# Attention groups of two heads of each key head on halves of the array, with scale, mask and maximum in one operation

**Profile.** One profiled execution on the slowest core, in us unless ns is written; L12 is line 12 of the kernel. 1 busy time (PEld: TensorE's weight loads), 2 busy tenths in 40 slices (PEclk: granted clock), 3 DMA queues, 4 the chain that ended last, 5 costly groups with the idle time before them and its releaser, 6 DMA issues.

```text
span 1642.3 us, 23113 instructions
## 1 busy us (share of the span) xinstructions
PE 1575.9 (96%) x9394; PEld 1458.5 (89%) x9394; DVE 868.3 (53%) x1587; ACT 664.4 (40%) x1116; POOL 17.7 (1%) x39
## 2 busy tenths in 40 slices
PE   6999999999988999999999999999998899999997
PEld 2699989998866899989999998999896589999997
DVE  5365445326685665545346554533667656555433
ACT  2443334334445543434344333333452654443431
POOL 0000000001000000000000000000000000000000
PEclk8999999999999999999999999999999999999998
DMA  7744774346301533474353367534550053333431
GB/s 277 293 139 128 286 292 165 125 166 238 131 1 55 181 124 128 143 281 136 128 185 116 129 258 290 200 126 165 196 193 2 16 190 129 121 124 128 136 125 73
DMA packets 68730, 259.47 MB, mean 158 GB/s; under 512 B 9037, under 2 KB 10094, under 8 KB 68240
## 3 DMA queue, kind: packets, MB, share of 16 engines
q1 hardware_dynamic: 63344, 240.30, 41.7%
q0 software_dynamic: 3328, 15.60, 2.4%
q10 hardware_dynamic: 1952, 2.10, 0.5%
HBM read 251.42 MB, written 6.55 MB: 157 GB/s over the span
## 4 chain that ended last, share of the span: by engine, by line
PE 86%; DVE 9%; DMA 2%; ACT 2%; issue 1%; ACTq 0%; DVEq 0%
PE bank L539 25%; PE bank L541 25%; PE bank L540 25%; PE bank L548 3%; PE bank L886 1%; DVE x L1357 1%; DVE y L1355 1%; DVE h_lo L1296 1%; PE bank L848 1%; PE bank L599 1%; PE bank L771 1%; DMA w_raw<-w_gu 1%; DVE w_lo L1246 1%; PE bank L638 1%; DVE sb_s L1540 1%
## 5 line engine op out<-in xcount | busy, mean ns | idle before, releaser
L539 PE MATMUL bank<-h_hi,w_hi 128*128 128x386 f32 (+1 forms) x1760 | 604.2, 343 | 9.6 <-DVE h_lo L1296 6.8
L1246 DVE TENSOR_TENSOR w_lo<-w_raw,w_hi 128x1024 fp32r<-128x1024 f32 (+2 forms) x288 | 373.5, 1297 | 451.3 <-ACT w_hi L973 449.8
L541 PE MATMUL bank<-h_hi,w_lo 128*128 128x386 f32 (+1 forms) x1760 | 596.3, 339 | 0.0
L540 PE MATMUL bank<-h_lo,w_hi 128*128 128x386 f32 (+1 forms) x1760 | 595.8, 339 | 0.0
L973 ACT ACTIVATE w_hi<-w_raw 128x1024 fp32r<-128x1024 f32 (+2 forms) x288 | 321.2, 1116 | 430.6 <-DMA w_raw<-w_dn 190.0
L539 PEld LDWEIGHTS bank<-h_hi,w_hi 128*128 128x128 f32 x1760 | 332.0, 189 | 29.5 <-issue 14.4
L540 PEld LDWEIGHTS bank<-h_lo,w_hi 128*128 128x128 f32 x1760 | 332.8, 189 | 0.0
L541 PEld LDWEIGHTS bank<-h_hi,w_lo 128*128 128x128 f32 x1760 | 332.3, 189 | 0.0
L540 PE MATMUL bank<-hid_lo,w_hi 128*128 128x384 f32 x704 | 236.6, 336 | 0.0
L541 PE MATMUL bank<-hid_hi,w_lo 128*128 128x384 f32 x704 | 236.5, 336 | 0.0
L539 PE MATMUL bank<-hid_hi,w_hi 128*128 128x384 f32 x704 | 236.5, 336 | 0.0
(11 more groups left out here) (185 smaller groups left out, 989.9 us busy)
## 6 DMA issues: line engine op xcount, KB each, us to landing
w_raw<-w_gu SPq DMA_DIRECT2D x176, 512.0 KB, 3.5
w_m<-w_mod SPq DMA_DIRECT2D x144, 512.0 KB, 6.2
w_raw<-w_dn SPq DMA_DIRECT2D x64, 704.0 KB, 4.0
w_raw<-w_in SPq DMA_DIRECT2D x26, 512.0 KB, 3.7
w_raw<-w_out SPq DMA_DIRECT2D x16, 512.0 KB, 3.5
cst<-consts POOLq DMA_DIRECT2D x8, 688.0 KB, 8.8
spc<-spec POOLq DMA_DIRECT2D x8, 576.0 KB, 5.2
spec<-f_spec POOLq DMA_DIRECT2D x2, 1280.0 KB, 9.3
```

Of the source, the lines that this page charges most:

```text
L539: mm(out, w_hi[:, wn, c], rhs_hi, start=first, stop=False)
L540: mm(out, w_hi[:, wn, c], rhs_lo, start=False, stop=False)
L541: return mm(out, w_lo[s][:, c], rhs_hi, start=False, stop=last)
L1246: TT(w_lo[unit % RAW][:, 0:n], w_raw[unit % RAW][:, 0:n], w_hi[:, unit % HIS, 0:n], ALU.subtract).then_inc(unit_lo.sem, 1)
```

**Starting point.**

- median of 3 runs: 1646.0 us (1642.4 to 1646.72)
- span of the profiled execution, beside the nearest of the three times: 1642.3 us, 1642.4 us
- TensorE matmul busy: 1575.9 us (96%)
- VectorE busy: 868.3 us (53%)
- ScalarE busy: 664.4 us (40%)
- mean granted TensorE clock: 0.988
- first scores of layer 0, and first matmul of its output projection: at 467.21 us, at 513.41 us

**Computes.**

```python
def trunk_layer(x, m, latent, ctx_k, ctx_v, g, wg, wu, wd, w_in, w_out, conv_w, ...):
    h = rmsnorm(x, g[0]) * (1 + m[:, :, 0, 1]) + m[:, :, 0, 0]
    x = x + 0.5 * m[:, :, 0, 2] * rmsnorm(swiglu(h, wg[0], wu[0], wd[0]), g[1])
    h = rmsnorm(x, g[2]) * (1 + m[:, :, 1, 1]) + m[:, :, 1, 0]
    p = h @ w_in
    ...
    y_f = fourier_mix(p[..., :o1])
    y_h = hyena_mix(p[..., o1:o2], conv_w, ...)
    ...
    y = jnp.concatenate([y_f, y_h, y_a], axis=-1) @ w_out
    x = x + m[:, :, 1, 2] * rmsnorm(y, g[3])
    ...

# one block of 128 latent queries (context tokens: their own 128 keys, no mask, no cache)
s_loc = jnp.einsum('bnqhgd,bnshd->bnhgqs', qb, kband, preferred_element_type=F32) * scale
s_loc = jnp.where(valid[None, :, None, None], s_loc, -jnp.inf)
s_ctx = jnp.einsum('bnqhgd,bchd->bnhgqc', qb, ck, preferred_element_type=F32) * scale
p = jax.nn.softmax(jnp.concatenate([s_loc, s_ctx, s_sink], axis=-1), axis=-1)
```

**Modification.** A group now holds a block of queries and two query heads of each of the two key heads. The keys of the two key heads lie on the two halves of the partitions, with no zeros between them. A score matmul contracts over 64 partitions, in turn the lower and the upper half. The products with the values alternate between the two halves of the output partitions with 256 columns each. On VectorE one operation per head adds the mask to the scores, scales by -1/8, writes the result, and takes the minimum with the negated sink. The exponential reads it with the scale -1. VectorE's order changes so that the maximum of group 1 comes before the normalisation of group 0, and the Fourier matmuls are split around the scores of group 1.

```diff
-GROUPS = [(0, 0), (1, 1), (1, 0), (2, 1), (2, 0), (0, 1)]
+GROUPS = [(0, 0), (1, 0), (1, 1), (2, 0), (2, 1), (0, 1)]
...
-        kpad = mx("kpad", [P, 2, 2 * NCTX + NLAT])
+        keys = mx("keys", [P, NCTX + NLAT + PAST])
...
+                pool.dma_start(keys[:, T:T + PAST], kcache[layer]).then_inc(mix_loaded.sem, 16)
...
-                pool.wait_ge(kpad_zero.sem, kpad_zero.at(layer, 1))
-                pool.sem_inc(pool_stage.sem, 1)
-                for i in range(NKV):
-                    pool.dma_start(kpad[i * HD:(i + 1) * HD, i, T:T + PAST],
-                                   kcache[layer, i * HD:(i + 1) * HD, :]).then_inc(mix_loaded.sem, 16)
...
 
 
                 def scores(g):
-                    qt, kv = GROUPS[g]
-                    keys = slice(0, NCTX) if qt == 0 else slice(NCTX, T + PAST)
+
+                    qt, jp = GROUPS[g]
+                    ks = slice(0, NCTX) if qt == 0 else slice(NCTX, T + PAST)
                     if g:
 
                         pe.wait_ge(s_done.sem, s_done.at(layer, g))
-                    for j in range(QPK):
-
-                        out = bank[j][:, 0:NLAT + PAST] if qt else bank[0][:, j * NCTX:(j + 1) * NCTX]
-                        last = mm(out, prj[:, TQ + j, rows[qt]], kpad[:, kv, keys], start=True, stop=True)
+                    for jj in range(2):
+                        for kv in range(NKV):
+                            r_ = slice(kv * HD, (kv + 1) * HD)
+                            out = bank[2 * kv + jj][:, 0:NLAT + PAST] if qt else bank[kv][:, jj * NCTX:(jj + 1) * NCTX]
+                            last = mm(out, prj[r_, TQ + 2 * jp + jj, rows[qt]], keys[r_, ks], start=True, stop=True)
                     last.then_inc(score_done.sem, 1)
-                pe.wait_ge(kpad_done.sem, kpad_done.at(layer, 1))
-                scores(0)
-
-                pe.wait_ge(fa_copied.sem, fa_copied.at(layer, 1))
-                for ct in range(2):
+
+                def fourier(ct):
+
                     for i, (tt, cs) in enumerate(((1, 0), (1, 1), (2, 0), (2, 1))):
                         mm(bank[4][:, ct * NLAT:(ct + 1) * NLAT], fa[:, tt, ct, cs * P:(cs + 1) * P],
                            fn_lat[:, tt - 1, cs, :], start=i == 0, stop=i == 3)
                     for cs in range(2):
                         last = mm(bank[5][:, ct * P:(ct + 1) * P], fa[:, 0, ct, cs * P:(cs + 1) * P], fn_ctx[:, cs, :],
                                   start=cs == 0, stop=cs == 1)
-                last.then_inc(cat_in.sem, 1)
-
+                    return last
+                pe.wait_ge(keys_done.sem, keys_done.at(layer, 1))
+                scores(0)
+
+                pe.wait_ge(fa_copied.sem, fa_copied.at(layer, 1))
+                fourier(0)
                 pe.wait_ge(yh_done.sem, yh_done.at(layer, 2))
                 scores(1)
+                fourier(1).then_inc(cat_in.sem, 1)
                 scores(2)
 
                 pe.wait_ge(cat_lo.sem, cat_lo.at(layer, 2))
                 pe.wait_ge(vt_copied.sem, vt_copied.at(layer, 1))
                 for g in range(6):
-                    qt, kv = GROUPS[g]
+                    qt, jp = GROUPS[g]
                     nb = 1 if qt == 0 else (NLAT + PAST) // P
                     pe.wait_ge(p_done.sem, p_done.at(layer, g + 1))
                     for kb in range(nb):
...
@@ -878,13 +879,14 @@
                     if g + 3 < 6:
                         scores(g + 3)
                     pe.wait_ge(pt_copied.sem, pt_copied.at(layer, g + 1))
-                    if g >= 2:
-
-                        pe.wait_ge(cat_lo.sem, cat_lo.at(layer, g + 1))
+                    if g:
+
+                        pe.wait_ge(cat_lo.sem, cat_lo.at(layer, g + 2))
                     for kb in range(nb):
                         vb = 0 if qt == 0 else 1 + kb
-                        last = mm(bank[7][kv * HD:(kv + 1) * HD, :], vtok[:, vb, kv * HD:(kv + 1) * HD],
-                                  prob_t[:, kb, :, :], start=kb == 0, stop=kb == nb - 1)
+                        for kv in range(NKV):
+                            last = mm(bank[7][kv * HD:(kv + 1) * HD, 0:2 * P], vtok[:, vb, kv * HD:(kv + 1) * HD],
+                                      prob_t[:, kb, 2 * kv:2 * kv + 2, :], start=kb == 0, stop=kb == nb - 1)
                     last.then_inc(pv_done.sem, 1)
...
             def mixers(layer):
                 def exponentials(g):
                     nk = NCTX if GROUPS[g][0] == 0 else NLAT + PAST
-                    act.wait_ge(negmax.sem, negmax.at(layer, g + 1))
+                    act.wait_ge(s_done.sem, s_done.at(layer, g + 1))
                     for j in range(QPK):
                         last = A(sb_s[g % 3][:, j, 0:nk + 1], sb_s[g % 3][:, j, 0:nk + 1], ACT.Exp,
-                                 bias=stat[:, g % 3, 1, j:j + 1], accum_out=stat[:, g % 3, 2, j:j + 1])
+                                 bias=stat[:, g % 3, 0, j:j + 1], scale=-1.0, accum_out=stat[:, g % 3, 2, j:j + 1])
                     last.then_inc(exp_done.sem, 1)
 
...
-                for i in range(NKV):
-                    r_ = slice(i * HD, (i + 1) * HD)
-                    A(kpad[r_, i, 0:NCTX], prj[r_, TK, PC], ACT.Copy)
-                    last = A(kpad[r_, i, NCTX:T], prj[r_, TK, PL], ACT.Copy)
-                last.then_inc(kpad_done.sem, 1)
+                A(keys[:, 0:NCTX], prj[:, TK, PC], ACT.Copy)
+                A(keys[:, NCTX:T], prj[:, TK, PL], ACT.Copy).then_inc(keys_done.sem, 1)
...
                     for kb in range(nk // P):
@@ -1118,9 +1116,8 @@
                     if g + 2 < 6:
                         exponentials(g + 2)
                     act.wait_ge(pv_done.sem, pv_done.at(layer, g + 1))
-                    r_ = slice(kv * HD, (kv + 1) * HD)
-                    A(h_hi[r_, 4:8, qt * P:(qt + 1) * P], bank[7][r_, :].rearrange("p (a b) -> p a b", a=4),
-                      ACT.Copy).then_inc(cat_hi.sem, 1)
+                    A(h_hi[:, 4 + 2 * jp:6 + 2 * jp, qt * P:(qt + 1) * P],
+                      bank[7][:, 0:2 * P].rearrange("p (a b) -> p a b", a=2), ACT.Copy).then_inc(cat_hi.sem, 1)
...
-                nc.vector.memset(kpad[:, :, :], 0.0).then_inc(kpad_zero.sem, 1)
...
 
                 def softmax(g):
 
-
-                    qt, kv = GROUPS[g]
+                    qt, jp = GROUPS[g]
                     nk = NCTX if qt == 0 else NLAT + PAST
                     s_, st = sb_s[g % 3], stat[:, g % 3]
+                    sinks = vsink[:, :].rearrange("p (k j a) -> p k j a", k=NKV, a=1)[:, :, 2 * jp:2 * jp + 2, :]
+                    CP(s_[:, :, nk:nk + 1].rearrange("p (k j) a -> p k j a", k=NKV), sinks).then_inc(dve_step.sem, 1)
+                    ch.step()
                     dve.wait_ge(score_done.sem, score_done.at(layer, g + 1))
-                    if qt == 0:
-                        TS(s_[:, :, 0:nk], bank[0][:, :].rearrange("p (h k) -> p h k", h=QPK), HD ** -0.5, None,
-                           ALU.mult).then_inc(dve_step.sem, 1)
-                        ch.step()
-                    for j in range(QPK if qt else 0):
-                        STT(out=s_[:, j, 0:nk], in0=bank[j][:, 0:nk], scalar=HD ** -0.5,
-                            in1=mask[:, qt - 1, :], op0=ALU.mult, op1=ALU.add).then_inc(dve_step.sem, 1)
-                        ch.step()
-                    CP(s_[:, :, nk:nk + 1],
-                       vsink[:, kv * QPK:(kv + 1) * QPK].rearrange("p (h a) -> p h a", a=1)).then_inc(s_done.sem, 1)
-                    dve.wait_ge(dve_step.sem, ch.at(ch.n))
-                    dve.wait_ge(s_done.sem, s_done.at(layer, g + 1))
-                    nc.vector.tensor_reduce(st[:, 0, :], s_[:, :, 0:nk + 1], AX.X, ALU.max).then_inc(dve_step.sem, 1)
-                    dve.wait_ge(dve_step.sem, ch.at(ch.step()))
-                    TS(st[:, 1, :], st[:, 0, :], -1.0, None, ALU.mult).then_inc(negmax.sem, 1)
+                    for kv in range(NKV):
+                        for jj in range(2):
+                            j, head = 2 * kv + jj, kv * QPK + 2 * jp + jj
+                            src, add = ((bank[j][:, 0:nk], mask[:, qt - 1, :]) if qt else
+                                        (bank[kv][:, jj * NCTX:(jj + 1) * NCTX], mask[:, 0, NLAT:NLAT + PAST]))
+                            last = nc.vector.tensor_tensor_reduce(
+                                out=s_[:, j, 0:nk], in0=src, in1=add, scale=-(HD ** -0.5),
+                                scalar=vsink[:, head:head + 1], op0=ALU.add, op1=ALU.min, accum_out=st[:, 0, j:j + 1])
+                    last.then_inc(s_done.sem, 1)
...
                 softmax(0)
                 low(1, [(h_lo[:, 2:4, 0:T], yh[:, :, :], h_hi[:, 2:4, 0:T])])
+                softmax(1)
                 normalise(0)
                 low(2, [(h_lo[:, 0:2, LAT], bank[4][:, :].rearrange("p (a b) -> p a b", a=2), h_hi[:, 0:2, LAT]),
```

(20 more changed lines are left out.)

**After the run.** The edit saved 1.4% of the run time.

The changed kernel takes 1621.05 us (median of 4 runs, 1618.9 to 1622.23) against 1646.36 us beside it (1642.4 to 1650.39). The ratio on record is 0.9855, with a 95% interval of 0.984 to 0.987: 1.5% faster. (The two medians divided give 0.9846, which lies in the interval.)

What follows compares the result with a forecast made beforehand. Attention was taken as bound by a ring of three engines, not TensorE's own work. Savings of 5.2 and 6 us, 11 a layer and 22 for two, less 2, gave 1646 - 20 = 1626 us, range 1617 to 1637.

Steps and rivals of the forecast that it cites:

- The late groups: Late attention stage: transposes, copies and value products run one behind the other, 5.9 us a group; shorter products save 5.2 us a layer.
- Halves of the array run side by side: Attention matmuls on TensorE: scores fall from 2.85 to about 1.5 us, value products from 2.79 to about 1.5.
- If the row halves took turns: Attention score matmuls: without side-by-side row halves about 8 us come back, giving 1634 us.
- The fused operation costs about 0.5 us a head: VectorE in attention: priced like scale-and-mask, about 0.5 us each, so release of the score banks moves little.
- The early ring: Early attention stage, three groups: 1.3 us from scores and about 0.7 from VectorE's shorter group, 6 us a layer.
- 2 us off for mode changes and new waits: Taken off the 22 us saved in two layers' attention, for mode changes of the array and new waits.
- The strongest rival: VectorE in attention: fused operations cost 1.6 us a head, its group passes 8 us, about 1655 us; chance of slower 0.05.

Runs made afterwards that it cites:

- scores in turns: The changed kernel with its score matmul loops swapped, the two of the lower row half first, then the two of the upper: 1619.78 us, ratio 0.9836.

**Why the prediction was right, and where it was off.**

The forecast was 1626 us, 20 us less than before; measured were 1621.05, 25 us less by the medians and 23.1 by the profiled spans. **The cause of the gain is that a group's turn of the ring TensorE, VectorE, ScalarE got shorter in the attention stage: the two stages fell from 93.6 to 70.6 us, and that is 23.0 of the 23.1 us between the spans.** A stage runs from the first scores to the first matmul of the output projection. The products with the values on column halves give 5.1 us a layer, the scores on row halves together with the fused operation 4.6, and 2.2 come from Fourier matmuls that no longer stand ahead of the first latent scores.

These three are read at a granted clock of 1.00, on layer 0 of the kernel before (46.2 us) and of the changed kernel with its score matmuls in another order (33.9 us), whose score matmuls take as long as the changed kernel's (1.57 and 1.56 us). Layer 0, in us:

| kernel | first scores to those of group 1 | three turns, scores of group 1 to those of group 4 |
|---|---|---|
| before | 5.24 | 15.37 |
| before, with the fused operation | 5.24 | 17.14, of which 1.7 lost to half clock |
| changed, without the fused operation | 3.01 | 15.89 |
| changed, scores on the whole array | 3.07 | 15.44 |
| changed, scores in another order | 3.02 | 12.10 |

- *The late groups are a ring of transposes, copies and value products, 5.9 us a group, and lose 5.2 us a layer.* Right. The ring became 4.64 us, and all of it is the products, 2.79 to 1.52, so 5.1 us for four groups. With the products alone put back on the whole width the ring was 5.82 us again and the kernel at ratio 0.9922 to before, against 0.9855 for the whole change.
- *Halves of the array run side by side: scores 2.85 to 1.5, products 2.79 to 1.5.* Right: 1.56 and 1.52 us, and records of the two halves start within 30 ns of each other. The page "TensorEngine Tiling (Array Packing)" of the Trainium skill (Overview, Theoretical Speedup) gives up to twice for a dimension of 64 or less. The trace agrees, with 1.8 times for both.
- *If the row halves took turns, about 8 us would come back.* This was the unsure part, as no row showed row halves. With the scores alone back on the whole array the ratio is 0.9912, so 0.0057 of 1646 us or 9 us came back, and at the same clock the stage is 4.7 us longer. The size holds.
- *The fused operation costs about 0.5 us a head, so the banks are released no earlier.* Right: 0.54 us from one to the next, 2.2 us for four, where scale, mask and sink copy took 2.1.
- *The early ring gains 1.3 us from the scores and 0.7 from VectorE's shorter group in each of three groups, 6 us a layer.* Here is the failed step: the two were priced as terms that add, and they are not. The table shows three turns of 15.4 us before. With the fused operation alone they stay as long once the 1.7 us lost to half clock are taken off: in two turns the scores of 2.85 us still wait for a release that comes no earlier, and in the third TensorE's own row of scores, products and transposes (2.85, 1.07 and 1.48 us) is about as long as VectorE's group of 5.5 was. With the halved scores but without the fused operation they stay at 15.9, because VectorE's group of 5.85 us sets the pace. Only both together bring 12.1, which is 3.3 us less, and the scores of the last latent group give 1.3 more: 4.6 in place of 6. For the same reason the parts undone one at a time cost about 9 us (fused operation), 9 (scores) and 11 (products), together 29, more than the whole gain of 24 (0.0145 of 1646).
- *Nothing was set down for the Fourier matmuls.* This term is missing in the sum. From the first scores to those of group 1 it is 5.24 us in both kernels with the old order and 3.0 to 3.1 in all with the new one, 2.2 us a layer. The last group, of context queries, gave 0.4 more. So the 11 us a layer against the 12.3 measured at full clock are near in part by luck: the early ring was 1.4 too high and these 2.6 were left out.
- *2 us off for mode changes and new waits.* Something of this was paid. The first eight Fourier records behind scores on halves take 1.92 us on the chain where it was 1.73, in two places of a layer, and with the scores back on the whole array it was 1.73 again: up to 0.8 us for both layers, already inside the numbers above. The larger loss was another: a short stretch at half clock in each layer, about 1.4 us each, and in the kernel before in one layer of two (47.4 against 46.2 us). With it the sum closes: 2 x 12.3 - 2.8 + 1.2 = 23.0 us.

The strongest rival, fused operations of 1.6 us each, did not arise: they took a third of that. What stays open: the new order of VectorE's work and the split Fourier matmuls were not run alone, so the 2.2 us are read from the chain and not from a run that puts this order back.

**What to carry to other kernels.**

In a stage where several engines pass work round in a ring, price the whole turn after the change, not each saving in the rows of before. Where two engines' parts of a turn are about as long, cutting one of them is worth nothing: three early turns took 15.4 us before, 15.4 to 15.9 with either cut alone and 12.1 with both, so that the fused operation was worth 0 us alone and 9 us beside the halved matmuls. Look also for work that stands between the last stage and the first turn, as the Fourier matmuls did here. Where heads of 64 share a 128-wide array, put two different heads on its halves, without zero-filled keys. Four records of one half ahead of the other's cost nothing here, and six cost 0.5 us a group.

**What the runs showed of the hardware.**

- TensorE let a matmul of the other half start ahead of earlier ones in its queue. The rows don't name the half; two series of starts, each with the same spacing, tell them apart. With four records of the lower half in front the upper half's first started with the lower's first, and the four pairs took 1.57 us against 1.56 in alternation. With six in front it started 0.49 us late, with the third of the lower half, and the twelve took 2.00 us instead of 1.52. The page "TensorE: Matmul & The Clock Gate" of the Trainium skill (Part 3, on packing small matmuls) has matmuls start in program order with only weight loads pulled ahead; these traces show otherwise, and the measurement decides. The instructions built for TensorE from these two kernels stand in the order of the loops, lower half first.
- Going back from matmuls on row halves to the whole array cost about 0.2 us: the eight Fourier records behind the scores took 1.92 us on the chain with the scores on halves and 1.73 with the scores on the whole array.
- A short stretch at half clock falls into 10 of the 16 stages of these eight traces. In the changed kernel, by window in layer 0:

```profile
475.00:484.00 9.00, 6.95 (x38) 3.72 (x36) 8.32 (x31) 6.21 (x21) 0.00 (x0) 0.81 0.00 0
```

  A granted clock of 0.81 means that part of these 9 us ran at the lower of the two levels, 1.2 GHz. It came where TensorE stood and waited for VectorE's fused operations (1.6 us idle ahead of the scores at 478.69), and those scores took 2.10 us instead of 1.56. The wait alone does not tell it: with the scores in turns the same scores of layer 0 stood behind the same 1.6 us of waiting, and the stage ran at 1.00. The price is read from one kernel with its two layers at different clocks: with the scores in turns the stages took 33.9 us at 1.00 and 35.4 at 0.95, so 1.4 us. A stage that TensorE spends waiting can lose this much or not from one layer to the next, so stages are compared at the same granted clock.
- The fused operation on VectorE, reading 384 scores from PSUM and 384 mask values, writing 384 results and the minimum, took 0.61 us and 0.54 us from start to start, where scale and mask alone took 0.55 and 0.46 us (1.94 for four).
